# Depthwise convolution taps read from PSUM, and 26 weight pieces rounded on ScalarE instead of GpSimd

### Which function is being tuned?

```python
def _dwconv(u, w, bias):
    ch = u.shape[-1]
    out = lax.conv_general_dilated(u, w[:, None, :], window_strides=(1,),
                                   padding=[(CONV_PAD, CONV_PAD)],
                                   dimension_numbers=('NWC', 'WIO', 'NWC'),
                                   feature_group_count=ch)
    return out + bias

def _ssd_branch(h, w_in, conv_w, conv_b, dt_bias, A, d_skip, norm_w, w_out, h0_f, h0_b, with_out):
    proj = h @ w_in                      # z, then x, B, C, then dt
    ...
    xbc = jax.nn.silu(_dwconv(rest[..., :CONV_DIM], conv_w, conv_b))
    xs = xbc[..., :D_INNER].reshape(b, l, N_GROUPS, HEADS_PER_GROUP, SSM_HEAD_DIM)
    ...
    y_f, s_f = _ssd_scan(xs, dt[:, :, 0], A[0], bm, cm, h0_f, with_out)
    y_b, s_b = _ssd_scan(flip(xs), flip(dt[:, :, 1]), A[1], flip(bm), flip(cm), h0_b, with_out)
```

### What was edited?

The padded tile and its copy are gone: the taps read the projection bank in PSUM, each over the columns that lie inside the sequence. The next projection into a bank waits for the last tap instead of the copy. VectorE's `conv` calls are moved: both units of a pair are run in slots 2, 4 and 6. GpSimd keeps the first 12 of its 38 pieces; the 26 that it rounded between the scan's operations are ScalarE's.

```diff
@@ -365,7 +365,7 @@
         btok = [v3(s0.take(512), 4), v3(sx.take(512), 4)]
         xtok = [v3(s0.take(4 * 512), 4) for _ in range(2)]
         cbm = [a.take(512).rearrange("p (d b n) -> p d b n", d=2, b=2) for a in (s0, sx)]
-        cpad = [s0.take(2 * 260).rearrange("p (s n) -> p s n", s=2) for _ in range(2)]
+        s0.take(2 * 2 * 260)
         cacc = [s0.take(512) for _ in range(2)]
         xE = [s0.take(512), sx.take(512)]
         s0.take(512)
@@ -702,8 +702,9 @@
             return NTH[(p, "d", s - 1, 3) if s > 0 else (p - 1, "d", LAST, 1)]
 
         P_MOE = 2 * S_MOE
-        P_POOL, P_SSMOUT = 2 * S_DT, 2 * S_SSMOUT
-        N_POOL = P_SSMOUT - P_POOL
+        P_POOL = 2 * S_DT
+        N_POOL = 8 + SPL
+        P_ACT = P_POOL + N_POOL
 
         def z_bank(i, c):
 
@@ -933,9 +934,6 @@
                 pool.tensor_copy(hi[:, p, :], raw[:, slot(u), (p % 2) * PIECE:(p % 2 + 1) * PIECE]).then_inc(first_hi, 1)
             for r in range(SPL):
                 hi_grp(r)
-            pool.wait_ge(xsplit_done, norms(N_SSM + 4))
-            for t in cpad:
-                pool.memset(t, 0.0).then_inc(zeroed, 1)
             for r in range(SPL, 8 + SPL):
                 hi_grp(r)
             for g in range(N_GROUPS):
@@ -961,33 +959,20 @@
 
                 pool.wait_ge(dt_x, 3)
                 pool.wait_ge(tr_copy, 5 * g + 4)
-                def ahead(k):
-                    r = 8 + SPL + (k if g == 0 else 6 + 10 * (g - 1) + k)
-                    if r < N_POOL and (g > 0 or k < 6):
-                        hi_grp(r)
-
                 xE_(0)
                 xE_(1)
-                ahead(0)
                 xE_(2)
                 pool.wait_ge(cv_out, 6 * (g + 1))
                 ce_(0)
                 ce_(1)
-                ahead(1)
                 xE_(3)
                 xE_(4)
                 ce_(2)
-                ahead(2)
                 xE_(5)
                 ce_(3)
-                ahead(3)
                 ce_(4)
-                ahead(4)
                 for q in range(5, NQ):
                     ce_(q)
-                    ahead(q)
-                ahead(8)
-                ahead(9)
 
             pool.wait_ge(po_t, 9)
             pool.tensor_tensor(xres[:, 0, :], xres[:, 0, :], mptmp, ALU.add).then_inc(first_added, 1)
@@ -1359,7 +1344,11 @@
                     pe.wait_ge(xmod_done, norms(12))
                 for c in range(2):
                     if h == 0 and n > 0:
-                        pe.wait_ge(pr_copy, 2 * n - 1 + c)
+                        before, g_, i_ = ssd_order[n - 1]
+                        if before == "z":
+                            pe.wait_ge(pr_copy, 2 * n - 1 + c)
+                        else:
+                            pe.wait_ge(cv_acc, 6 * g_ + (2 * i_ if before == "x" else CONV_B) + c + 1)
                     w = 512 if kind == "x" or (kind == "bc" and c == 0) else SEQ
                     o = bank[c][:, 0:w]
                     for t in range(4):
@@ -1512,7 +1501,7 @@
 
             def late_fill(g, n):
 
-                pe.wait_ge(*((pr_copy, 12) if g == 0 else (gn_copy, N_GROUPS - 1)))
+                pe.wait_ge(*((cv_acc, 12) if g == 0 else (gn_copy, N_GROUPS - 1)))
                 fill(bank[0][:, 0:256] if g == 0 else bank[5][:, 256:512], n)
 
             def scan(g, k):
@@ -1969,7 +1958,7 @@
 
             def hi_to(n):
                 while spl[0] < min(n, P_MOE):
-                    if not P_POOL <= spl[0] < P_SSMOUT:
+                    if not P_POOL <= spl[0] < P_ACT:
                         hi_piece(spl[0])
                     spl[0] += 1
 
@@ -2247,17 +2236,15 @@
                 else:
                     act.wait_ge(piece_used, 2 * (S_GRP + u) + 2)
                 if n == 0:
-                    act.wait_ge(zeroed, 4)
+                    act.wait_ge(xsplit_done, norms(N_SSM + 4))
                 if n >= 2:
-                    act.wait_ge(cv_acc, n - 1)
                     act.wait_ge(cv_out, n - 1)
                 ns = 1 if i == CONV_C else 2
                 ch = (4 * g, 4 * g + 1, 4 * g + 2, 4 * g + 3, 16 + g, 20 + g)[i]
                 a = V_CONVW + (D_CONV // 2) * 24 + ch
                 src = bank[i % 2][:, 0:ns * SEQ]
                 A_(cacc[n % 2][:, 0:ns * SEQ], src, ACT.Identity, scale=cols[:, a:a + 1],
-                   bias=cols[:, V_CONVB + ch:V_CONVB + ch + 1])
-                A_(cpad[n % 2][:, 0:ns, 2:2 + SEQ], v3(src, ns), ACT.Copy).then_inc(pr_copy, 1)
+                   bias=cols[:, V_CONVB + ch:V_CONVB + ch + 1]).then_inc(pr_copy, 1)
 
             def conv_out(g, i):
                 n = 6 * g + i
@@ -2682,11 +2669,11 @@
 
                 while spl[0] < min(n, P_MOE):
                     p = spl[0]
-                    if P_POOL <= p < P_SSMOUT:
+                    if P_POOL <= p < P_ACT:
                         dve.wait_ge(g_hi, p - P_POOL + 1)
                     else:
                         dve.wait_ge(*((first_hi, p + 1) if p < SPL else
-                                      (hi_ready, p + 1 - SPL - (N_POOL if p >= P_SSMOUT else 0))))
+                                      (hi_ready, p + 1 - SPL - (N_POOL if p >= P_ACT else 0))))
                     lo_sub(p, slot(unit_of_split(p // 2)), p % 2, lo_ready)
                     spl[0] += 1
 
@@ -3043,18 +3030,15 @@
                 ch = (4 * g, 4 * g + 1, 4 * g + 2, 4 * g + 3, 16 + g, 20 + g)[i]
                 ns = 1 if i == CONV_C else 2
                 dve.wait_ge(pr_copy, 2 * conv_unit(g, i) + i % 2 + 1)
-                o = v3(cacc[n % 2][:, 0:ns * SEQ], ns)
-
-                def tap(t):
-                    a = V_CONVW + t * 24 + ch
-                    return cpad[n % 2][:, 0:ns, t:t + SEQ], cols[:, a:a + 1]
-
+                o, x = (v3(t[:, 0:ns * SEQ], ns) for t in (cacc[n % 2], bank[i % 2]))
                 side = [t for t in range(D_CONV) if t != D_CONV // 2]
                 for j, t in enumerate(side):
                     if j > 0:
                         dve.wait_ge(cv_v, 3 * n + j)
-                    x, w = tap(t)
-                    STT(o, x, w, o, ALU.mult, ALU.add).then_inc(cv_v if t < D_CONV - 1 else cv_acc, 1)
+                    a, by = V_CONVW + t * 24 + ch, t - D_CONV // 2
+                    to = o[:, :, max(0, -by):SEQ - max(0, by)]
+                    STT(to, x[:, :, max(0, by):SEQ - max(0, -by)], cols[:, a:a + 1], to, ALU.mult, ALU.add
+                        ).then_inc(cv_v if t < D_CONV - 1 else cv_acc, 1)
 
             def norm_ab(g):
 
@@ -3070,6 +3054,8 @@
                    ALU.subtract).then_inc(gf_done, 1)
 
             def project(g, k):
+                if g < N_GROUPS and k in (2, 4, 6):
+                    conv(g, k - 1)
                 lo_to(used_by(g - 1, k) + SPL - 1)
                 if g == N_GROUPS:
                     if k in (1, 2):
@@ -3077,8 +3063,6 @@
                     if k in (5, 6):
                         norm_lo(k - 5)
                     return
-                if 2 <= k <= 7:
-                    conv(g, k - 2)
                 if k == 9:
                     dve.wait_ge(cb_t, g + 1)
                     for d in range(2):
@@ -3136,6 +3120,8 @@
             def scan(g, k):
                 if k == 0 and g > 0:
                     gated(g - 1)
+                if g + 1 < N_GROUPS and k in (2, 4, 6):
+                    conv(g + 1, k - 2)
                 if k in (2, 4):
                     state(g, k // 2 - 1)
                 project(g + 1, k)
@@ -3148,6 +3134,8 @@
                     seg(g, k)
 
             for k in range(SLOTS):
+                if k in (2, 4, 6):
+                    conv(0, k - 2)
                 project(0, k)
                 if k == 7:
                     dve.wait_ge(dt_t, 1)
```

### What did one profiled run look like?

One profiled execution on the slowest core, in us unless ns is written; L12 is line 12 of the kernel. 1 busy time (PEld: TensorE's weight loads), 2 busy tenths in 40 slices (PEclk: granted clock), 3 DMA queues, 4 the chain that ended last, 5 costly groups with the idle time before them and its releaser, 6 DMA issues.

```text
span 1864.1 us, 25616 instructions
## 1 busy us (share of the span) xinstructions
PE 1799.0 (97%) x10135; PEld 1319.2 (71%) x10136; DVE 1144.9 (61%) x1453; ACT 893.3 (48%) x1410; POOL 138.3 (7%) x107
## 2 busy tenths in 40 slices
PE   6989999999999999899999999999999999999997
PEld 5976788888888877677788566665666666655563
DVE  3266476765657787698867665555555565545544
ACT  3335573222246645465666455455454454444433
POOL 1000000000000124444510000000000000000000
PEclk9999999999999999999999999999999999999999
DMA  9456215656355532022249999999999999999995
GB/s 355 145 204 250 91 46 181 209 197 202 137 196 188 164 93 68 26 89 68 91 163 375 368 390 405 409 412 413 412 405 412 412 413 410 408 412 412 412 407 240
DMA packets 182457, 498.21 MB, mean 267 GB/s; under 512 B 10347, under 2 KB 62907, under 8 KB 167995
## 3 DMA queue, kind: packets, MB, share of 16 engines
q1 hardware_dynamic: 181760, 495.93, 70.5%
q10 hardware_dynamic: 571, 0.57, 0.1%
HBM read 495.42 MB, written 1.05 MB: 266 GB/s over the span
## 4 chain that ended last, share of the span: by engine, by line
PE 75%; DVE 9%; DMA 5%; SPq 4%; ACT 3%; issue 2%; POOL 1%; ACTq 0%; DVEq 0%; POOLq 0%
PE bank L1003 12%; PE bank L1004 11%; PE bank L1005 11%; PE bank L1693 9%; PE bank L1685 4%; PE bank L1268 4%; PE bank L1270 4%; PE bank L1269 4%; DMA raw<-in_moe_gu_w_dram 3%; DVE ar L3057 3%; SPq L853 2%; SPq L848 1%; DVE lo L2678 1%; PE bank L1368 1%; PE bank L1369 1%
## 5 line engine op out<-in xcount | busy, mean ns | idle before, releaser
L2697 DVE TENSOR_TENSOR lo<-raw,hi 128x1024 fp32r<-128x1024 f32 x182 | 216.3, 1221 | 171.4 <-ACT hi L1987 169.8
L2678 DVE TENSOR_TENSOR lo<-raw,hi 128x1024 fp32r<-128x1024 f32 x172 | 213.5, 1247 | 145.8 <-ACT hi L1967 142.4
L1967 ACT ACTIVATE hi<-raw 128x1024 fp32r<-128x1024 f32 x130 | 137.2, 1061 | 260.1 <-PE bank L1270 172.7
L1987 ACT ACTIVATE hi<-raw 128x1024 fp32r<-128x1024 f32 x182 | 186.4, 1056 | 149.2 <-DMA raw<-in_moe_gu_w_dram 56.2
L1003 PE MATMUL bank<-hi,xg_t 128*128 128x512 f32 x448 | 182.5, 407 | 2.8 <-DVE lo L2697 1.2
L1004 PE MATMUL bank<-lo,xg_t 128*128 128x512 f32 x448 | 175.2, 391 | 0.0
L1005 PE MATMUL bank<-hi,xg_t 128*128 128x512 f32 x448 | 174.9, 390 | 0.0
L2697 DVE TENSOR_TENSOR lo<-ar,hi 128x1024 fp32r<-128x1024 f32 x94 | 112.0, 1222 | 93.1 <-ACT hi L1987 92.0
L1003 PE MATMUL bank<-hi,hth 128*128 128x512 f32 x400 | 160.0, 400 | 2.6 <-DVE lo L2697 2.6
L1004 PE MATMUL bank<-lo,hth 128*128 128x512 f32 x400 | 156.0, 390 | 0.0
L1005 PE MATMUL bank<-hi,htl 128*128 128x512 f32 x400 | 155.8, 390 | 0.0
(11 more groups left out here) (400 smaller groups left out, 3436.0 us busy)
## 6 DMA issues: line engine op xcount, KB each, us to landing
raw<-in_moe_gu_w_dram SPq DMA_DIRECT2D x126, 1024.0 KB, 16.7
raw<-in_moe_down_w_dram SPq DMA_DIRECT2D x60, 1024.0 KB, 16.9
ar<-in_moe_gu_w_dram SPq DMA_DIRECT2D x59, 1024.0 KB, 18.4
out_slot<-in_moe_gu_w_dram SPq DMA_DIRECT2D x39, 1024.0 KB, 16.4
ar<-in_moe_down_w_dram SPq DMA_DIRECT2D x33, 1024.0 KB, 16.1
raw<-in_ada_w_dram SPq DMA_DIRECT2D x14, 2048.0 KB, 8.8
raw<-in_ffn_gu_w_dram SPq DMA_DIRECT2D x22, 1024.0 KB, 5.2
raw<-in_ffn_down_w_dram SPq DMA_DIRECT2D x22, 1024.0 KB, 4.9
```

Source lines behind the costliest of these rows:

```text
L1967: A_(hi[:, p % SPL, :], raw[:, slot(u), (p % 2) * PIECE:(p % 2 + 1) * PIECE], ACT.Copy).then_inc(hi_ready, 1)
L1987: A_(hi[:, q % SPL, :], m_raw(i)[:, (q % 2) * PIECE:(q % 2 + 1) * PIECE], ACT.Copy).then_inc(m_hi, 1)
L2678: TT(lo[:, p % SPL, :], raw[:, u, h * PIECE:(h + 1) * PIECE], hi[:, p % SPL, :].bitcast(F32), ALU.subtract).then_inc(done, 1)
L2697: TT(lo[:, q % SPL, :], src[:, (q % 2) * PIECE:(q % 2 + 1) * PIECE], hi[:, q % SPL, :].bitcast(F32), ALU.subtract).then_inc(m_lo, 1)
```

### How fast was the old version?

| | |
|---|---|
| time, median of 3 | 1865.52 us (1864.11 to 1866.02) |
| the profiled execution | 1866.04 us, span 1864.1 us, granted clock 0.993 |
| PE busy | 1799.0 us (97%) |
| DVE busy | 1144.9 us (61%) |
| ACT busy | 893.3 us (48%) |
| POOL busy | 138.3 us (7%) |
| rounding on POOL, L926 | 38 pieces, 51.1 us, mean 1352 ns |
| rounding on ACT, L1967 | 130 pieces, 137.2 us, mean 1061 ns |
| rests on DVE, L2678 | 172 pieces, 213.5 us, mean 1247 ns |

### Did it help?

The kernel now needs 1.4% more time.

The changed kernel took 1892.10 us (median of 4, 1890.62 to 1893.35) against 1865.16 us (median of 4, 1864.11 to 1866.02): a ratio of 1.0144, 95% interval 1.0127 to 1.0162. It is 27 us slower.

What follows compares the result with a forecast made beforehand. TensorE was taken to set the scan's pace, busy 18.00 of 20 us. About 24 us of new waits against 15 to 18 us of returned idle time gave 6 to 8 us slower: 1872 us, range 1858 to 1884.

Steps and rivals of the forecast that it cites:

- the price of the new waits: TensorE's waits for the last tap: about 4 us in slot 4, 1 in slot 2, others; about 24 us in all.
- The taps get faster: VectorE's wide convolutions: four taps fall from 4.80 to about 2.9 us, freeing some 26 us over 20 convolutions.
- The added wait: Scan slot 4: the first bank comes free only after its last tap, so TensorE stands about 2.6 us.
- the second bank: Scan slot 4: after the state update and second conv this bank comes free late, another 1.5 us of TensorE wait.
- The stretch ahead of the scan: Projections before the scan: 3 us of new TensorE waits.
- What comes back: Idle time caused by VectorE and GpSimd: 7 us back in the first scan group, 4 in each other, 15 to 18.
- 6 to 8: Net slowdown in us stated for the whole kernel, new waits against returned idle time.
- The route named for the other side: Scan stage: relieved VectorE reaches taps earlier, bank waits shrink to a third, idle time returns: about 1858 us; faster 0.30.

### Why was the prediction wrong: right mechanism, too small a loss?

The forecast was 1872 us with a range of 1858 to 1884; the kernel took 1892.10 us, 27 us more than before. The step that failed is the price of the new waits: the sum put them at 24 us, at their own length, and the clock behind them at nothing. They measured 30.8 us, and the lower clock took about 9 us more (items 2, 3 and 5).

The main cause of the loss: TensorE may write the next projection into a PSUM bank only when VectorE has run the last of four chained taps from it, instead of when ScalarE has copied it out. Two kernels that differ in that wait alone took 1904.35 and 1874.09 us, so it costs 30.3 us. The medians give an account of the whole change in one order of steps:

| step | from, to (us) | difference |
|---|---|---|
| ScalarE rounds 26 pieces, old order | 1865.69, 1860.18 | -5.5 |
| VectorE's order: pairs of units in slots 2, 4, 6, copy kept | 1860.18, 1874.09 | +13.9 |
| TensorE waits for the last tap, copy kept | 1874.09, 1904.35 | +30.3 |
| taps from PSUM, no copy | 1904.35, 1892.10 | -12.3 |

Each term is the price beside the steps above it and can be another in another order: in the changed kernel, giving GpSimd its pieces back took 1.9 us off, within the noise, where the same step was worth 5.5 us to the kernel before.

1. **The taps get faster: right.** The forecast put four taps at 2.9 us after 4.80; they took 3.08, and the 80 wide taps gave back 24.8 us where 26 were forecast. But PSUM isn't the faster source as such: the shortest SBUF taps before took about as long, only those beside a GpSimd operation took more. From the chain of the kernel before (start, duration; L3057 is the tap), and GpSimd's timeline in the same stretch:

```profile
731.62 1.72 DVE ar L3057
...
733.37 1.42 DVE ar L3057
...
734.81 0.76 DVE ar L3057
```
```profile
731.07 1.71 POOL L959 TENSOR_TENSOR ar<-ar 128x512 f32<-128x512 f32 x1 [5.37 <-ACT ar L2342]
732.73 1.50 POOL L926 CAST hi<-raw 128x1024 fp32r<-128x1024 f32 x1
```

   The first tap ends 0.6 us after GpSimd's first operation, the second 0.6 us after its second, and the third, alone, takes 0.76. Before, 35 of the 96 taps took over 0.8 us, and each of them ran beside GpSimd for at least 0.86 us; the taps that ran beside nothing of GpSimd took at most 0.753. From PSUM no tap took over 0.749 us, and 0.750 with GpSimd rounding all its 38 pieces again, where 29 wide taps ran beside its operations. The Trainium skill, "SBUF — State Buffer", section "Who interferes with whom", says that a VectorE instruction with two SBUF inputs contends with a GpSimd instruction that reads SBUF, and one with at most one such input, outside the performance modes that use a second port, doesn't; by that rule, these rows agree.

2. **The added wait: right in kind, too small in sum.** For slot 4 the forecast was that TensorE stands about 2.6 us for the first bank, from the end of the VectorE operation ahead of the taps and their length; it stood 2.67, behind the same operations. The further 1.5 us for the second bank did not show as a wait, because the projection into the first bank ran at the lower clock (0.43 us per matmul instead of 0.23) and took up that time. All waits for a tap came to 30.8 us (26.9 in front of projections, 3.9 in front of filler matmuls) where the sum had about 24: 6.8 us ahead of the scan where it had 3, and 24.0 in the first three scan groups where it had 21.

3. **The stretch ahead of the scan: mis-sized, 3 us forecast, 10.3 measured.** The forecast gave its 3 us without a working. VectorE isn't free there: it runs the polynomial of dt (the scan's step sizes), one small operation after the other, and the taps come behind it. VectorE, then TensorE, in the changed kernel (L3040 is the tap, L1357 and L1359 the projection):

```profile
659.85 1.75 DVE L3011 RECIPROCAL ar<-ar 128x256 f32<-128x256 f32 x1
...
663.61 3.18 DVE L3017 SCALAR_TENSOR_TENSOR ar<-ar 128x256 f32<-128x256 f32 x7
...
669.38 6.09 DVE L3040 SCALAR_TENSOR_TENSOR ar<-bank,cols,ar 128x508 f32<-128x508 f32 x8
...
666.77 0.39 PE L1359 MATMUL bank<-xh_t,lo 128*128 128x512 f32 x1
672.61 0.77 PE L1357 MATMUL bank<-xh_t,hi 128*128 128x512 f32 x1 [5.46 <-DVE ar L3040]
```

   Before, that busy stretch of VectorE was harmless, since nothing in the bank waited for it. Afterwards TensorE stood 5.46 us here and 1.37 us at the next unit. Its granted clock was 0.66 in the mean from 670 to 680 us, which is 3.4 us of 10; but it was low from 671.0 and the first matmul started at 672.61, so about 2.6 us of that were lost to matmuls. 5.46 + 1.37 + 2.6 = 9.4 of the 10.3 us. The pair of kernels that differ in the wait alone shows it too: from the reciprocal to the first transposes behind this stretch they take 26.3 us when the copy frees the bank and 37.6 when the last tap does.

4. **What comes back: nearly right.** The forecast was that 15 to 18 us of the idle time before return, 7 in the first scan group and 4 in each of the others. TensorE's idle time from 640 to 1000 us rose from 19.8 to 36.4 us although 30.8 us of new waits were added; what is left over, 14.2 us, is what returned. In the first group, from the first transposes to the end of the first norm sums, the rows are, before and after, and then TensorE's waits for a tap after:

```profile
685.90:781.50 95.60, 86.39 (x502) 67.83 (x501) 67.34 (x86) 53.87 (x105) 38.49 (x30) 0.95 0.19 56
```
```profile
696.20:793.00 96.80, 86.09 (x502) 68.10 (x501) 57.35 (x86) 56.16 (x103) 26.49 (x22) 0.95 0.16 48
```
```profile
PE bank L1357 <- DVE ar L3040: 4.9, 3, 2.7
PE bank L995 <- DVE ar L3040: 3.9, 1, 3.9
```

   Idle time rose by 1.5 us (9.2 to 10.7) with 8.8 us of new waits in it, so 7.3 us came back, as forecast. In the second and third groups it was 3.0 and 3.1 us, in the last 0.3.

5. **The clock: the term that was left out.** The sum counted waits at their own length. The granted clock of the scan layer fell from 0.99 to 0.96 over 360 us, as the matmuls after a wait ran at the lower level, 1.2 GHz instead of 2.4. That is 10 to 11 us, of which 8.7 fell on running matmuls. The Trainium skill, "TensorE: Matmul & The Clock Gate", section "HAM oscillation — how this bites in real kernels", describes this: bursts of matmuls between waits start cold each time. The trace agrees with it at 672.61 and 742.75 us, but not at every wait: over that of 1.37 us the clock stayed at 1.00 (685 to 690 us). One place was tested: with filler matmuls put into the wait of 5.46 us the clock stayed up, and the 48 matmuls behind it took 10.9 us instead of 13.2. But the filler held the projection up by 2.8 us, and the kernel's median, 1894.08 us, was no better. The sum over all places, about 9 us, is worked out from the rows and no run tested it.

With the measured sizes the same sum reads 30.8 (waits) - 14.2 (returned) + about 9 (clock) = about 25 of the 27 us; 2 us stay unassigned. The 14.2 is no reading of its own but what makes the first two terms agree with the idle time. Forecast was 24 - 15 to 18, which is 6 to 9 and not "6 to 8"; and 7 us in one group with 4 in each of three others would be 19, not 18. Neither slip explains the miss.

The route named for the other side, that the relieved VectorE would reach the taps earlier, had one good term and one bad one. ScalarE rounding the 26 pieces in the kernel before made it 5.5 us faster (1860.18 us). But VectorE stood 20.9 us in front of the taps until ScalarE had taken the bank, and the new order had a price of its own: with the copy back and the bank freed by it, the kernel still took 1874.09 us, 13.9 us more than the kernel with the old order (9.1 by the profiled spans). Why the old order wasn't kept is an argument from the code and was not tried: it ran the taps of the last x unit a slot later, behind VectorE work that waits for TensorE's work after the very projection that needs the bank, so the two engines would have waited for each other. If that is so, the order and its price belong to holding the bank as well.

Late pieces were not the cause: with GpSimd rounding all 38 again and the rest of the change kept, the kernel took 1890.24 us.

### What carries over to other kernels?

A copy out of PSUM looks like waste by its 0.59 us on an engine with room, but it is what frees the bank; dropping it moves the release behind a chain of four operations of another, busier engine. Price that by the time at which the last reader can finish, with everything that stands in front of it in its engine's order, at every place where the bank is reused, also ahead of the main loop. Add to the new waits of TensorE what its clock can lose behind them: here about 9 us on 30.8. And split a change of two independent halves: here one half alone was worth 5.5 us. What the taps gained from PSUM was freedom from GpSimd, so look first at who runs beside a slow operation.

### What did the runs show of the hardware?

A tap that reads PSUM took 0.744 to 0.748 us in the mean and never over 0.749, 0.750 in the kernel in which GpSimd rounds 38 pieces; the same tap from SBUF had a median of 0.752 and reached 1.789 beside GpSimd's operations, and without them at most 0.753. TensorE's clock was already at its lower level when TensorE resumed after a wait of 2.67 us (742.75), with 2.4 us of the scan's matmuls before the wait and 512-column matmuls at full clock ahead of these, as it was after one of 5.46 us (672.61): 0.43 us between matmuls of 512 columns against 0.23. After a wait of 1.37 us (687.58) it was at full clock. Where filler matmuls filled the wait ahead of 672 us, the clock stayed up, and the 48 projection matmuls behind it took 10.9 us instead of 13.2. Two kernels that differ in one wait of TensorE alone differ in idle time by 19.3 us (24.9 and 44.1 of 360) and in granted clock by 0.03 (0.97 and 0.94).
